# A hybrid decoder layer: late W_ada pieces moved into the MoBA heads, causal mask cleared in P by GpSimd, products with V four slots behind

**Profile.** How to read it: one execution, slowest core, us unless ns; L and a number is a source line. 1 busy time by engine, 2 the same in 40 slices (tenths; PEclk the granted TensorE clock), 3 DMA queues, 4 the chain that set the end, 5 groups by cost and what they waited for, 6 DMA issues and landing times.

```text
span 1049.3 us, 21362 instructions; the slowest of 8 cores (1042.0 to 1049.3 us)
## 1 busy us (share of the span) xinstructions
PE 983.0 (94%) x7461; PEld 528.6 (50%) x7534; DVE 640.7 (61%) x957; ACT 554.7 (53%) x746; POOL 296.1 (28%) x320
## 2 busy tenths in 40 slices
PE   0589999999999999999999999999999999999998
PEld 0345555444567666766644444444444444444443
DVE  1367336577453233232359899974997559866985
ACT  3377334344899999998954454510545015412430
POOL 1134555723000000250029844320243103310330
PEclk9999999999899999998999999999999999999999
DMA  9984447312011101369523433320342104220216
GB/s 244 289 235 99 81 82 121 58 25 41 2 23 22 17 18 17 97 140 220 151 38 71 109 76 86 61 41 1 81 100 42 21 3 112 50 37 16 66 78 242
DMA packets 51975, 86.91 MB, mean 83 GB/s; under 512 B 36384, under 2 KB 36384, under 8 KB 49440
## 3 DMA queue, kind: packets, MB, share of 16 engines
q1 hardware_dynamic: 46544, 59.32, 20.0%
q0 software_dynamic: 5328, 26.23, 15.1%
HBM read 94.99 MB, written 8.39 MB: 99 GB/s over the span
## 4 chain that ended last, share of the span: by engine, by line
PE 78%; DVE 8%; issue 6%; DMA 5%; ACT 2%; SPq 1%; DVEq 0%; ACTq 0%
PE psum L618 68%; PE psum L801 7%; DVE arena L1236 5%; DMA arena<-x 5%; DVE arena L979 2%; PE psum L641 2%; PE psum L667 1%; ACT arena L946 1%; ACT arena L887 1%; ACT arena L914 1%; DVE arena L1184 0%; DVE arena L1056 0%; PE psum L731 0%; SPq L401 0%; SPq L399 0%
## 5 line engine op out<-in xcount | busy, mean ns | idle before, releaser
L618 PE MATMUL psum<-arena 128*128 128x512 bf16 (+7 forms) x4565 | 888.9, 342 | 53.8 <-DVE arena L1028 36.9
L618 PEld LDWEIGHTS psum<-arena 128*128 128x128 bf16 (+4 forms) x4638 | 390.0, 99 | 449.0 <-issue 71.8
L946 ACT ACTIVATE arena<-psum 128x1024 bf16<-128x1024 f32 x272 | 252.5, 1077 | 10.2 <-PE psum L618 7.7
L1236 DVE SCALAR_TENSOR_TENSOR arena<-psum,arena 128x1023 f32<-128x1023 f32 (+1 forms) x176 | 224.4, 1280 | 29.2 <-ACT arena L971 18.9
L979 DVE TENSOR_TENSOR arena<-psum,arena 128x1024 f32<-128x1024 f32 (+7 forms) x254 | 174.2, 701 | 89.6 <-PE psum L618 73.0
L612 POOL TENSOR_TENSOR arena<-arena 128x1024 bf16<-128x1024 f32 x44 | 107.9, 2453 | 302.5 <-ACT arena L949 245.1
L971 ACT ACTIVATE arena<-psum,arena 128x1024 f32<-128x1024 f32 x88 | 105.7, 1202 | 78.0 <-PE psum L618 63.1
L801 PEld LDWEIGHTS psum<-arena 128*128 128x128 bf16 x2176 | 98.1, 98 | 49.4 <-issue 14.7
L801 PE MATMUL psum<-arena 128*128 128x65 bf16 x2176 | 112.1, 195 | 7.2 <-DVE arena L979 5.1
L970 ACT ACTIVATE arena<-psum 128x2 f32<-128x2 f32 x44 | 7.5, 170 | 184.3 <-PE psum L618 177.0
L1184 DVE RECIPROCAL arena<-psum 128x4 f32<-128x4 f32 x64 | 11.7, 183 | 144.5 <-PE psum L801 144.3
(11 more groups left out here) (90 smaller groups left out, 376.8 us busy)
## 6 DMA issues: line engine op xcount, KB each, us to landing
arena<-x SPq DMA_DIRECT2D x32, 512.0 KB, 11.8
arena<-w_up POOLq DMA_DIRECT2D x22, 512.0 KB, 5.2
arena<-w_down SPq DMA_DIRECT2D x22, 512.0 KB, 4.0
arena<-w_ada SPq DMA_DIRECT2D x4, 2048.0 KB, 31.0
arena<-w_ada POOLq DMA_DIRECT2D x8, 1024.0 KB, 7.7
out<-arena SPq DMA_DIRECT2D x15, 512.0 KB, 2.7
arena<-w_in POOLq DMA_DIRECT2D x6, 1024.0 KB, 9.4
arena<-w_out SPq DMA_DIRECT2D x8, 512.0 KB, 4.5
```

The costliest lines, as they stand in the source:

```text
L618: return e.matmul(out, lhsT=lhsT, rhs=rhs, start=start, stop=stop)
L946: e.activation(out=pt[n % NPT], in_=psum[:, ((n + 2) % 3) * 1024:((n + 2) % 3) * 1024 + 1024], func=AF.Exp).then_inc(p_sb, 1)
L1236: return e.scalar_tensor_tensor(out=cbuf[:, c_lo:c_hi], in0=src, scalar=cw[:, q_, ch:ch + 1], in1=cbuf[:, c_lo:c_hi], op0=ALU.mult, op1=AL ...
```

**Old kernel.**

| what | us |
|---|---|
| time, median of 3 | 1049.79 (1049.4 to 1050.89) |
| profiled execution, span of the slowest core (core 4) | 1049.3 |
| spans of the 8 cores in it | 1042.0 to 1049.3 |
| first to last start of an exponential | 268.3 to 529.9 |

**Reference program.**

```python
mod = (silu(c) @ w_ada + b_ada)            # 1024 -> 6 x 1024
sh1, sc1, gt1, sh2, sc2, gt2 = split(mod, 6)
hn = rms_norm(x, g_mix) * (1 + sc1) + sh1  # x: 2048 x 1024
proj = hn @ w_in                           # MoBA q,k,v and FoX q,k,v (8 heads of 64 each), gate logits
# MoBA: q,k normed, partial rotary; a query sees its own 256-key block (causal)
#   and the 3 past blocks with the highest q . mean(k); softmax; times V
# FoX: q,k normed; softmax(q k / 8 + cum_q - cum_k, causal); times V
x = x + gt1 * (concat(o_moba, o_fox) @ w_out)
hn = rms_norm(x, g_ffn) * (1 + sc2) + sh2
u = causal_conv3(hn @ w_up) + conv_b       # 1024 -> 2 x 2816
x = x + gt2 * ((silu(u[:, :2816]) * u[:, 2816:]) @ w_down)
```

**Patch.**

1. The late W_ada pieces leave the projections. They are loaded from the end of the projections on and multiplied in heads 1 to 7, in slots 1 and 2 and slots 13 and 14 (two turns to a place, 12 places), into PSUM bank 7; the four pieces that are broadcast to all partitions (segments 2 and 5) are cut into halves of 256 columns. Bank 7 is handed round between transposes, pieces and rows by counts.
2. The mask products go. GpSimd clears the upper triangle of each diagonal block in `pt` with an affine select behind the exponential (up to two instructions a slot, one for two blocks that lie in one bank), and the product with V waits for it.
3. Products with V run four slots behind instead of three, with six `pt` buffers instead of five, and one `oN` buffer instead of two.
4. The transposes for the next head move from slots 3, 5, 8, 13 to slots 6, 11, 16 and slot 4 of the head itself, ordered q low, k low, q high, k high.
5. The first eight tiles of x are loaded during pair 3 of the heads, others behind pairs 5 and 7; w_out is loaded and multiplied in heads 6 to 10, one or two pieces a place.

```diff
-    LATE = [(4, 0), (4, 1), (3, 0), (3, 1), (2, 0), (2, 1), (5, 0), (5, 1)]
+    LATE = [(2, 0), (2, 1), (4, 0), (4, 1), (3, 0), (3, 1), (5, 0), (5, 1)]
...
-    for q_, n in enumerate((41, 46, 51, 56, 61, 66, 80, 92)):
-        BEFORE.setdefault(n, []).append(("L", q_))
-        BEFORE.setdefault(n + 2, []).append(("LD", q_))
...
-    LOOK = 3
+    LOOK = 4
...
+    for hg in range(1, 16):
+        for q_, t_ in enumerate((6 - SLOTS, 11 - SLOTS, 16 - SLOTS, 4)):
+            TJ[SLOTS * hg + t_] = (hg, q_)
+    QK_NEED = {0: 2, 4: 3, 8: 4}
...
+    places = iter([SLOTS * h_ + t_ for h_ in range(1, 8) for t_ in (1, 13)])
+    for p_, (seg_, half_) in enumerate(LATE):
+        for part in (range(2) if seg_ in (2, 5) else (None,)):
+            n = next(places)
+            EU[n], EU[n + 1] = (p_, part, 0), (p_, part, 1)
...
+    WOUT_AFTER = {SLOTS * 8 + 4: (0,), SLOTS * 8 + 9: (1, 2), SLOTS * 9 + 4: (3,), SLOTS * 9 + 9: (4, 5),
+                  SLOTS * 10 + 4: (6,), SLOTS * 10 + 9: (7,)}
...
# SyncE, behind the transposes of pair pr, chunk c
+                if pr == 3:
+                    if c == 0:
+                        e.wait_ge(qk_ps, 32)
+                        load_wout(0)
+                        load_wout(1)
+                    load_x(((0,), (1, 2, 3), (4, 5, 6), (7,))[c])
+                    if c == 3:
+                        load_wout(2)
+                        load_wout(3)
+                        load_wout(4)
+                elif pr == 4 and c >= 1:
+                    load_wout(4 + c)
...
# GpSimd
+        for n in range(NSL):
+            if n in MASKS:
+                e.wait_ge(p_sb, n + 1)
+                for at in MASKS[n]:
+                    if len(at) == 2:
...
+                        e.affine_select(out=both, in_=both, pattern=[[0, 2], [1, 128]], compare_op=ALU.is_ge, fill=0.0,
+                                        base=0, channel_multiplier=-1).then_inc(msk_sb, 1)
+                    else:
...
+                        e.affine_select(out=blk, in_=blk, pattern=[[1, 128]], compare_op=ALU.is_ge, fill=0.0,
+                                        base=0, channel_multiplier=-1).then_inc(msk_sb, 1)
+            if n in eu_load:
+                p_, done_n = eu_load[n]
+                e.wait_ge(ada_ps, done_n)
+                load_late(p_)
+            for p_ in WOUT_AFTER.get(n, ()):
+                e.wait_ge(wout_in[p_ % 2], 16 * (p_ // 2 + 1))
...
+                e.tensor_tensor(out=woutb[:, p_, :], in0=stage[p_ % 2], in1=gtb[:, 0:1024], op=ALU.mult).then_inc(wout_sb, 1)
...
# TensorE
-                        last = mm(bank[:, o_:o_ + N], kT[0:W, j * 128:(j + 1) * 128], qT[0:W, q0:q0 + N],
-                                  True, not diag)
-                        if diag:
-                            last = mm(bank[:, o_:o_ + 128], ident_b, tribias_b, False, True)
+                        last = mm(bank[:, o_:o_ + N], kT[0:W, j * 128:(j + 1) * 128], qT[0:W, q0:q0 + N], True, True)
...
+            if n in EU:
+                p_, part, step = EU[n]
+                seg, wl = LATE[p_][0], wlate[p_ % 2]
+                if step == 0:
+                    free7(n)
+                    e.wait_ge(adal_in[p_ % 2], 16 * (p_ // 2 + 1))
+                if part is None:
+                    for jj in range(2 * step, 2 * step + 2):
+                        for k in range(8):
+                            last = mm(pbank(7)[:, jj:jj + 1], wl[:, k, jj * 128:(jj + 1) * 128], scb16[:, k:k + 1], k == 0, k == 7)
+                else:
+                    for k in range(4 * step, 4 * step + 4):
+                        last = mm(pbank(7)[:, 0:256], scbc3[:, k, :], wl[:, k, part * 256:(part + 1) * 256], k == 0, k == 7)
...
                 e.wait_ge(p_sb, m + 1)
+                if m in MASKS:
+                    e.wait_ge(msk_sb, mask_count[m])
```

More of the change, by code:

```diff
@@ L150, in build_program @@
     junk = sb(FQ_O + 8 * 4096, 1024, BF16)
-    wlate = [sb(FQ_O + 8192 * q_, 8 * 512, BF16).rearrange("p (k c) -> p k c", k=8) for q_ in range(2)] + wch[2:3]
     wada_b = wch[2:4]
@@ L160, in build_program @@
     kt = [sb(B3.take(4096), 2048, BF16) for _ in range(2)]
[L161 to L164, removed]
+    NPT = 6
+    pt = [sb(B3.take(2048), 1024, BF16) for _ in range(NPT)]
+    oN = sb(B3.take(4096), 2048, BF16).rearrange("p (i d) -> p i d", i=NT)
     assert B3.p <= slab_o
@@ L167, in build_program @@
     oT = sb(OT_O, 8 * T, BF16).rearrange("p (k t) -> p k t", k=8)
+    wlate = [sb(o_, 8 * 512, BF16).rearrange("p (k c) -> p k c", k=8) for o_ in (t2_o, OT_O + 3 * 8192)]
     MK_END = MV_O
@@ L175, in build_program @@
     woutb = sb(MV_O, 8 * 1024, BF16).rearrange("p (k c) -> p k c", k=8)
-    stage = [sb(MQ_O + 4096 * q_, 1024, F32) for q_ in range(2)]
+    stage = [sb(o_, 1024, F32) for o_ in (MQ_O + 8 * 4096, t2_o + 8192)]
     W16 = MV_O + 8 * 1024 * 2
@@ L296, in build_program @@
             first_job.setdefault((n // SLOTS, job[2]), job)
-    TJ = {}
[L299 to L306, removed]
+    MASKS = {}
+    mask_count = {}
+    done_ = 0
+    for n in range(NSL):
+        s_ = n % SLOTS
+        for b_ in range(2):
+            o_ = b_ * 512
+            at = []
+            for (c, j) in HEAD_BANKS[2 * s_ + b_]:
+                if j >= 4 * c:
+                    at.append(o_)
+                o_ += min(512, 512 * (c + 1) - 128 * j)
+            if at:
+                MASKS.setdefault(n, []).append(at)
+                done_ += 1
+        mask_count[n] = done_
+    GRP = (0, 2, 1, 3)
+    TJ = {}
+    for hg in range(1, 16):
+        for q_, t_ in enumerate((6 - SLOTS, 11 - SLOTS, 16 - SLOTS, 4)):
+            TJ[SLOTS * hg + t_] = (hg, q_)
+    QK_NEED = {0: 2, 4: 3, 8: 4}
+    RJ = {SLOTS * 15 + (6, 8, 11, 14)[r_]: r_ for r_ in range(4)}
+    TURNS = NSL
+    EU = {}
+    eu_load = {}
+    ada_done = [4]
+    ada_ord = {}
+    places = iter([SLOTS * h_ + t_ for h_ in range(1, 8) for t_ in (1, 13)])
[3 more added lines that the diff above has]
+            EU[n], EU[n + 1] = (p_, part, 0), (p_, part, 1)
+            ada_done.append(ada_done[-1] + 1)
+            ada_ord[(p_, part)] = ada_done[-1]
+        if p_ + 2 < len(LATE):
+            eu_load[n + 1] = (p_ + 2, ada_done[-1])
+    assert ada_done[-1] == 16 and not set(EU) & set(TJ)
+    bank7 = sorted([(n, "T") for n in TJ] + [(n, "E") for n in EU if EU[n][2] == 0] + [(n, "R") for n in RJ])
+    before7 = {}
+    seen = {"T": 4, "E": 4, "R": 0}
+    prev = "T"
+    for n, kind in bank7:
+        before7[n] = (prev, seen[prev])
+        seen[kind] += 1
+        prev = kind
+    WOUT_AFTER = {SLOTS * 8 + 4: (0,), SLOTS * 8 + 9: (1, 2), SLOTS * 9 + 4: (3,), SLOTS * 9 + 9: (4, 5),
+                  SLOTS * 10 + 4: (6,), SLOTS * 10 + 9: (7,)}
     def span(c, j):
@@ L360, in build_program @@
     ada_in = [S(f"ada_in{i}") for i in range(4)]
-    adal_in = [S(f"adal_in{i}") for i in range(3)]
+    adal_in = [S(f"adal_in{i}") for i in range(2)]
     wfl_in = S("wfl_in")
@@ L407, in sync_program, with load_x, load_wout @@
         e.dma_start(out=gtb, in_=bcast_d).then_inc(gtb_in, 16)
-        for pr in range(8):
[L409 to L424, removed]
+        def load_x(tiles):
+            for i in tiles:
+                e.dma_start(out=x1[:, i, :], in_=x_t[i]).then_inc(x_in[i], 16)
+        def load_wout(p_):
+            if p_ >= 2:
+                e.wait_ge(wout_sb, p_ - 1)
+            e.dma_start(out=stage[p_ % 2], in_=woutv[:, p_, :]).then_inc(wout_in[p_ % 2], 16)
+        for pr in range(8):
             for c in range(4):
@@ L428, in sync_program @@
                 e.dma_start_transpose(out=oT[:, pr, c * 512:(c + 1) * 512].rearrange("p (i t) -> p i t", i=4),
-                                      in_=oN[pr % 2][:, 4 * c:4 * c + 4, :].rearrange("p i d -> p (i d)")
+                                      in_=oN[:, 4 * c:4 * c + 4, :].rearrange("p i d -> p (i d)")
                                       ).then_inc(oT_in[pr % 2][c], 16)
+                if pr == 3:
[10 more added lines that the diff above has]
+                    load_wout(4 + c)
+                elif pr == 5 and c == 3:
+                    e.wait_ge(wout_sb, 8)
+                    load_x((8,))
+                elif pr == 7:
+                    if c == 0:
+                        e.wait_ge(qk_ps, 64)
+                    load_x(((9, 10), (11, 12), (13,), (14, 15))[c])
         for q_ in range(2):
@@ L464, in pool_program @@
         select(tri_f, ALU.is_ge, 0.0, 1, -1).then_inc(k_pool, 1)
[L465 to L468, removed]
+        e.wait_ge(k_pool, 4)
         e.tensor_copy(out=ident_b, in_=ident_f).then_inc(k_pool, 1)
@@ L519, in load_late @@
             sg, hf = LATE[p_]
[L520 to L525, removed]
+            e.dma_start(out=wlate[p_ % 2], in_=wada_v[:, 2 * sg + hf]).then_inc(adal_in[p_ % 2], 16)
         for it in FRONT:
@@ L582, in pool_program @@
                         gain(n - 3)
[L583 to L589, removed]
+        e.wait_ge(pj_ps, NU)
```

(83 more changed lines are left out.)

29 lines of the change are left out of this document (1 added, 28 removed).

**Effect.** The kernel needs nearly the same time, 0.4% more.

| what | before | after |
|---|---|---|
| time, median of 20 runs each | 1051.26 us | 1056.11 us |
| ratio, 95% interval | | 1.004 (1.0026 to 1.0053) |
| profiled execution, slowest core | 1049.3 us | 1054.7 us |

The change makes the kernel 0.4% slower.

A forecast was written before the change was run, and what follows sets the result against it. The prediction took TensorE to bound the projections and ScalarE the attention. It summed 1049.8 - 11 + 2 + 1 - 1.5 = 1040 us, said 1039 as pieces may fit without loss, range 1032 to 1046.

The forecast's parts named there:

- TensorE bounds the projections, taking the pieces out gives 11 us: Projections: TensorE sets the pace, so removing eight late W_ada pieces, 13.3 us of its work, was counted as 11 us saved.
- the price of the four pieces of single columns: Projections: four pieces of 32 weight loads with one column each, at 0.047 us, were put at 6.0 us of TensorE.
- the 2.3 us that the forecast took off for the end of the stage: End of projections: VectorE's evictions set the pace near the last piece, so 11 us was counted instead of 13.3.
- The pieces fit into TensorE's room in heads 1 to 6, +2 us: Heads 1 to 7: TensorE has room for the returning 13 us; two turns in a row may empty score buffers, +2 us.
- some 20 us of room in seven heads: Heads 1 to 7: TensorE needs 0.76 us per slot against ScalarE's 0.93, some 20 us over 119 slots.
- Spreading the x loads avoids the clock dip, -1.5 us: Attention, 475 to 485 us: spreading the burst of nine x tiles may avoid a clock fall to 0.53, mean -1.5 us.
- GpSimd hides the masks, under 1 us at the end: Attention: selects of 0.297 us should be hidden as products with V come a slot later; last mask adds under 1 us.
- The way to slower that the forecast named: All 16 heads: GpSimd's other work delays masks, 1 us a head plus clock dips, giving 1056 us; slower had chance 0.08.

**Why the prediction was wrong.**

The forecast was 1039 us, faster, with a range of 1032 to 1046; measured was 1056.1 us against 1051.3. The main cause of the outcome: moving the eight late W_ada pieces from the projections into heads 1 to 6 of attention saves 7.6 us ahead of attention and costs 14.5 us in these heads, 7.6 us by the pieces' products, for which TensorE has no room left, and 6.9 us by their loads, which hold up TensorE's instructions. With the pieces put back into the projections the kernel took as long as before the change (ratio 0.9999, 0.9984 to 1.0014); with their products and loads both left out it took 1039.5 and 1038.6 us, and heads 1 to 6 took 94.8 us instead of 109.3.

**TensorE bounds the projections, taking the pieces out gives 11 us.** Right in kind, too large: the first exponential starts at 259.7 us instead of 267.3, 7.6 us. The failed term is the price of the four pieces of single columns, 6.0 us for 128 weight loads at 0.047 us. That rate came from a stretch that also held 512-column products, so it was no price of the pieces alone. In attention a turn (TensorE's work for one slot) with 16 such loads and columns takes 0.97 us in the timeline instead of 0.60, 0.023 us each and 3 us for all 128. That gives 10.3 us for all pieces instead of 13.3, and 8.0 after the 2.3 us that the forecast took off for the end of the stage.

**The pieces fit into TensorE's room in heads 1 to 6, +2 us.** This step failed: the products cost 7.6 us. The forecast took 0.76 us of TensorE's work for each exponential against 0.93 us of ScalarE's, from a stretch at half clock scaled to full clock, and so some 20 us of room in seven heads. The traces show about half of that. Here is head 2 of core 5, first with neither products nor loads of the pieces, then with the products and no loads (window, its length, busy us and count of TensorE, its weight loads, VectorE, ScalarE and GpSimd, then granted clock, DMA share, GB/s):

```profile
294.31:310.39 16.08, 14.16 (x212) 9.78 (x209) 9.42 (x27) 15.85 (x19) 4.46 (x10) 1.00 0.12 11
...
296.32:313.63 17.31, 15.70 (x228) 11.16 (x225) 8.91 (x26) 16.11 (x19) 4.15 (x10) 1.00 0.05 10
```

On every core TensorE is busy 14.1 to 14.2 us in each of heads 1 to 6 without the pieces and 15.5 to 15.8 us with their products, while a head whose exponentials never wait takes 15.7 us. So the room was some 1.6 us a head, 9 us in the six heads that hold pieces, and the products, 9.2 us, use it up. What TensorE waits for is then no longer hidden. With the loads taken away, so that only products were left, heads 1 to 6 took 102.4 us on every core against 94.8 with neither; +7.6 us. When TensorE falls behind, ScalarE goes on only until the written score banks are used up: in the stall of head 4 on core 5 that was 1.5 us, less than two exponentials. The extra work comes in lumps, two turns in a row to a place, between transposes and the ends of chunks; whether single turns would have cost less was not tried. At the end of a chunk TensorE also waits for VectorE's eviction: 21.5 us in all over the attention, 5.1 before. Why that grew was not tested; both the transposes and the products with V had moved. That wait alone costs nothing: with neither loads nor products core 5 had 24.6 us of it, and heads 3, 4 and 6 took 15.7 to 15.8 us; where the pieces have used up the slack, ScalarE stands idle for 0.3 to 0.5 us at each place. Timelines of TensorE and of ScalarE of the changed kernel, core 5, behind one place in head 2:

```profile
306.00 1.04 PE L682 MATMUL psum<-arena 72*128 72x512 bf16 x6
...
307.06 1.03 PE L682 MATMUL psum<-arena 72*128 72x512 bf16 x6
...
308.32 0.46 PE L878 MATMUL psum<-arena 128*128 128x65 bf16 x10 [0.23 <-DVE arena L1056]
...
309.37 2.85 ACT L1023 ACTIVATE arena<-psum 128x1024 bf16<-128x1024 f32 x3 [0.40 <-PE psum L682]
```

Two turns hold four piece products each beside the scores (1.04 us instead of 0.60), the next product with V waits 0.23 us for VectorE, and a slot later ScalarE stands still for 0.40 us.

**Spreading the x loads avoids the clock dip, -1.5 us.** The step that left the largest hole. I had read the dip at 475 us before as something that heavy DMA does to the clock, and did not ask what stopped TensorE. The kernel before, core 4:

```profile
474.27 0.53 PE L641 MATMUL psum<-arena 128*70 128x128 bf16 x6 [1.57 <-issue]
```

It looks like the same stall: eight transposes cut in two, 1.57 us of waiting for nothing that the profile shows, with the DMA engines full of x loads, then half clock. The change spreads the x tiles, and heads 10 to 15 take 15.7 to 16.3 us on every core; but it brings six 1 MB loads into heads 1 to 6, and the forecast priced them at nothing. They cost 6.9 us there: 109.3 us with them, 102.4 without. Each stall costs twice: core 5 stood still for 3.3 us and then ran at half clock until about 346 us, and head 4 took 23.7 us there instead of the 16.9 that all eight cores took without the loads.

The Trainium skill, "Runtime: NRT & Kernel Launch", section "Instruction fetch mechanics", says that a sequencer refills its instruction memory in 16 KiB blocks over a DMA queue of its own and that crossing a block is "mostly hidden". The trace agrees on the block (one packet of 16 KB in the instruction queue just before TensorE goes on). On "mostly hidden" the measurement decides: without the loads no core waited in heads 1 to 6, with them 0.9 to 3.3 us were not hidden in head 4, and 7.67 us on one core of the kernel without the products. The Trainium skill, "DMA: Bandwidth & Descriptors", section "Issuing engines are not separate DMA queues", says that transfers started by ScalarE, SyncE or GpSimd all run on the same 16 engines and interleave. The trace agrees: around the stall of core 5 the packets of GpSimd's w_ada load and of SyncE's transposes ran among each other with the engines full (share 1.00 to 1.01), and there the instruction packet came late.

**GpSimd hides the masks, under 1 us at the end.** Mostly right. Selects took 0.30 and 0.41 us, and moving the mask back to TensorE made the kernel 5 us slower (1060.4 against 1055.3). The last mask costs 1.3 us at the end of attention, a little over the 1 us counted. The way to slower that the forecast named, GpSimd delaying the masks in every head, came true in head 9 alone: 2.2 to 2.3 us of waiting and a clock dip on three cores, 4.4 us of the head there. It is not the main cause: with the pieces back in the projections head 9 was worse (17.2 to 21.1 us) and the kernel as fast as before. That the forecast's figure for this way, 1056 us, is the time measured is chance.

**The sum.** Forecast -11 +2 +1 -1.5. Measured by medians of the cores: -7.6 ahead of attention, -0.6 in head 0, +13.5 in heads 1 to 6, -2.9 in the heads from 7 on, +0.7 behind attention. That makes +3.1; the kernel's time is its slowest core's, and single cores had more: head 0 took 20.7 us on two cores, head 9 20.2 to 20.3 on three.

Open: why the stall falls mostly in head 4 and not in the other heads, which have the same loads. In the kernel without the products it fell into heads 4 and 5, with the mask on TensorE into 2 and 3; that it goes with how the instruction blocks, the loads and the transposes meet is a guess. Smaller or earlier loads, which would test it, were not tried.

**What to carry to other kernels.**

An engine that is 10% free on the mean is full when a tenth is added, and from then on each of its own waits costs time: read the room from its busy time at full clock, not from a stretch at half clock, and add the waits that stand next to the extra work. A transfer moved into a stage of many short TensorE instructions can stop them: look there for idle time that ends with "issue" under a full DMA row, and count the half-clock time behind it too. When a dip shows in the profile of the kernel before, find what stopped the engine just ahead of it before pricing the cure.

**What the runs showed of the hardware.**

- TensorE's instructions arrive by DMA and can be late: in one core no instruction packet ran for 5.3 us while w_ada packets and transposes did, and TensorE stood still for 7.67 us; in the two kernels without the loads of pieces these stalls are gone from heads 1 to 6 on all 16 cores profiled.
- In the kernel after, the granted clock fell to 0.5 behind each stall of 2.2 us or more in head 4; the stalls of 0.9 to 1.4 us on cores 0 and 6 had no dip behind them, and head 4 took 17.6 and 18.2 us there instead of 21.5 to 24.2. The length of the stop alone does not decide it: in the kernel before, core 4, the clock fell behind one of 1.57 us.
- A GpSimd affine select in bf16 took 0.303 us on 128 columns and 0.406 us on 256; by a straight line through the two, an estimate, 0.2 us do not depend on the columns.
